# The FFN gate of a two-group trunk layer is summed on VectorE inside the first down pass

## The chip, the cores and the metric

The kernel runs on one core of one Trainium2 chip. The metric is the device time of one execution in microseconds; the median of three runs is compared. Engines: TensorE (PE; its weight loads are PEld), VectorE (DVE), ScalarE (ACT), GpSimd (POOL), SyncE (SP, which issues most loads).

## The reference

Two request groups, a prompt of 128 tokens and a sample of 512, share the weights of one trunk layer of width 1024. In short:

```python
mod = silu(cond) @ ada_w + ada_b          # six vectors of 1024 per group: sh1, sc1, gt1, sh2, sc2, gt2
h = rms_norm(x, norm_g[0]) * (1 + sc1) + sh1
y = mixer_sublayer(h)                     # input projection, four mixers, output projection
x = x + gt1 * rms_norm(y, norm_g[1])
h = rms_norm(x, norm_g[2]) * (1 + sc2) + sh2
a = dwconv_centred(h @ ffn_up, ffn_conv)  # 2 x 2816 channels, width 3
val, gate = split(a, 2)
y = (silu(gate) * val) @ ffn_down
x = x + gt2 * rms_norm(y, norm_g[3])
```

The change concerns `gt2`: for each group, 1024 columns, each a sum over the 1024 entries of `silu(cond)` times a column of `ada_w`. It is needed only in the last line.

## The kernel before

All 640 tokens (5 tiles of 128) go through together. Every large product is made in split form: a weight `RAW` is split into a rounded high half `WHI` (ScalarE, L777 or L969 in the up loop) and the rest `WLO` (VectorE, L1016 or L1425), the activation likewise, and three products are added. Weights come as units of 512 KB through a ring of four slots (`RING = 4`); the load of unit n waits for the use of unit n-4, SP issues them in order (L545 waits, L555 issues; L591 in the up loop). A planner fixes the order of units, and for each step how many units may be split ahead (`AHEAD = 3`, `goal`). A raw unit (`ada`) is not split: it is read as it is.

The output projection and the down projection (L1689) run in two passes over their weight chunks: three token tiles, then two. The down projection has 22 chunks (`FT`), each of 128 rows of `ffn_down`. A chunk's part of the activation is split into `ASHI` (ScalarE, L900) and `ASLO` (VectorE, L1340), three buffers deep. `ASHI` shares its place with `UP`, so ScalarE waits for the last product of the up stage first. The steps of each stage stand in `PLAN_OUT` and `PLAN_DOWN`; each engine walks the same list in its own order of instructions. `epi` is the epilogue of a token tile, `nrm` its second norm, `tr` its transpose (L1717) and the scaled copies to `HT2` (L781, L1404), `hi` and `lo` its two halves (L960, L1412).

The up stage is a loop of 11 turns of four tiles of 128 channels (L1515): ScalarE copies a tile to `UP` (L975), VectorE makes the convolution (L1433, L1437), ScalarE the SiLU (L979), VectorE the product `ACTF` (L1442).

The modulation vectors are made in pieces of 512 columns. Pieces 10 and 11 are the FFN gate. A piece has two steps. `ada`: 8 blocks of the raw weight times `COND` (the four-column SiLU of the condition) on TensorE (L1471, 16 instructions), four rows by 512 out, which VectorE copies to `MODROW` (L1054). `p2`: two matmuls with `SELHL` spread the rows of the two groups over all 128 partitions (L1504, 4 instructions), and VectorE adds the bias and multiplies with the norm weight (L1067, L1072), both of which GpSimd loads as broadcast rows (`BG`, L663 and L665) once the piece before is done. Piece 10 stood in `PLAN_OUT` between the transposes of token tiles 2 and 3, its `p2` at the end of it; piece 11 stood ahead of the first down chunk, its `p2` two chunks later. The up loop splits three units ahead of itself, so the first three units of piece 11 were split there too, though nothing read the halves.

## Time and the profile before

| | us |
|---|---|
| median of 3 runs | 900.6 (899.08 to 902.37) |
| profiled execution | 900.11 |
| its span | 898.4 |
| TensorE busy | 839.8 |
| VectorE busy | 528.2 |
| ScalarE busy | 350.4 |

The span runs from the first to the last instruction of the profile. Busy times of engines overlap each other. All other times below are counted from the start of the span.

### The profile page before, as it was taken

To read this page: it belongs to the slowest core of one execution; us is meant where nothing else is said; L and a number is where in the kernel's file an instruction comes from. 1 tells how busy PE (TensorE), PEld (TensorE's weight loads), DVE (VectorE), ACT (ScalarE), POOL (GpSimd) and SP (SyncE) were. 2 spreads that over 40 slices of the span, in tenths; PEclk is the share of its full clock that TensorE was granted. 3 is DMA by queue.
4 is the path that set the end of the run, shared out by engine and by line. 5 is a ranking of instruction groups with operands and counts; after the bars stand their busy time and mean duration, and the time that the engine had idled before them with its cause. 6 is when DMAs were issued, how large, how long until landed. Compare 5 with 4: busy or idle time off the path is not lost.

```text
span 898.4 us, 13013 instructions
## 1 busy us (share of the span) xinstructions
PE 839.8 (93%) x4891; PEld 738.5 (82%) x4891; DVE 528.2 (59%) x763; ACT 350.4 (39%) x555; POOL 84.8 (9%) x118
## 2 busy tenths in 40 slices
PE   2779989989999999989999999999999999999996
PEld 1569978878875678766999999999999967888785
DVE  2872285776656574778655555555556555434854
ACT  3782341321111043666344342443424433334642
POOL 2630023111110002631000000000000000000000
PEclk8879988998979899999999999999999999999999
DMA  9863116483433258436322313223132144333562
GB/s 293 269 187 95 47 53 168 132 138 106 129 94 110 68 169 269 156 96 179 103 71 70 92 49 93 70 70 88 52 93 70 47 146 158 117 123 111 192 203 96
DMA packets 99950, 109.54 MB, mean 122 GB/s; under 512 B 6999, under 2 KB 79863, under 8 KB 99655
## 3 DMA queue, kind: packets, MB, share of 16 engines
q1 hardware_dynamic: 94103, 95.77, 34.9%
q0 software_dynamic: 3952, 11.53, 5.0%
q10 hardware_dynamic: 1856, 1.71, 0.6%
q8 instruction: 25, 0.41, 0.2%
q14 instruction: 14, 0.11, 0.0%
HBM read 106.19 MB, written 2.82 MB: 121 GB/s over the span
## 4 chain that ended last, share of the span: by engine, by line
PE 81%; DVE 7%; DMA 4%; ACT 3%; issue 3%; SPq 1%; DVEq 0%; ACTq 0%
PE PAIR L1515 48%; PE PAIR L1689 21%; DMA RAW<-in_ada_w_dram 3%; PE PAIR L1646 2%; PE PAIR L1651 2%; PE PAIR L1525 2%; DVE WLO L1016 1%; PE PAIR L1486 1%; ACT WHI L777 1%; PE PAIR L1471 1%; PE PAIR L1660 1%; DMA RAW<-in_w_in_dram 1%; PE PAIR L1628 1%; PE PAIR L1504 1%; PE PAIR L1496 1%
## 5 line engine op out<-in xcount | busy, mean ns | idle before, releaser
L1515 PE MATMUL PAIR<-Hhi,WHI 128*128 128x320 f32 x960 | 227.2, 316 | 8.2 <-DVE SA L1177 3.7
L1515 PE MATMUL PAIR<-Hlo,WHI 128*128 128x320 f32 x960 | 225.1, 314 | 0.0
L1515 PE MATMUL PAIR<-Hhi,WLO 128*128 128x320 f32 x960 | 224.5, 313 | 0.0
L1016 DVE TENSOR_TENSOR WLO<-RAW,WHI 128x1024 fp32r<-128x1024 f32 (+1 forms) x115 | 142.2, 1247 | 57.7 <-ACT WHI L777 57.2
L1515 PEld LDWEIGHTS PAIR<-Hhi,WHI 128*128 128x128 f32 x960 | 164.4, 192 | 10.5 <-issue 6.3
L1515 PEld LDWEIGHTS PAIR<-Hlo,WHI 128*128 128x128 f32 x960 | 164.9, 192 | 0.0
L1515 PEld LDWEIGHTS PAIR<-Hhi,WLO 128*128 128x128 f32 x960 | 164.4, 191 | 0.0
L777 ACT ACTIVATE WHI<-RAW 128x1024 fp32r<-128x1024 f32 (+1 forms) x115 | 118.7, 1048 | 33.9 <-DMA RAW<-in_ada_w_dram 15.5
L1689 PE MATMUL PAIR<-WHI,ASHI 128*128 128x512 f32 x300 | 94.8, 397 | 4.9 <-DVE ASLO L1340 3.9
L1689 PE MATMUL PAIR<-WLO,ASHI 128*128 128x512 f32 x300 | 94.8, 397 | 0.0
L1689 PE MATMUL PAIR<-WHI,ASLO 128*128 128x512 f32 x300 | 94.7, 397 | 0.0
L975 ACT ACTIVATE UP<-PAIR 128x128 f32<-128x128 f32 x132 | 36.5, 350 | 139.6 <-PE PAIR L1515 139.6
L1437 DVE SCALAR_TENSOR_TENSOR CV<-UP,FW,CV 128x642 f32<-128x642 f32 x88 | 78.2, 888 | 12.9 <-DVE CV L1433 1.7
L1433 DVE TENSOR_SCALAR CV<-UP,FW 128x642 f32<-128x642 f32 x44 | 24.5, 556 | 88.0 <-ACT UP L975 86.9
L1689 PEld LDWEIGHTS PAIR<-WHI,ASHI 128*128 128x128 f32 x300 | 56.1, 189 | 20.2 <-issue 5.4
L1689 PEld LDWEIGHTS PAIR<-WLO,ASHI 128*128 128x128 f32 x300 | 56.9, 190 | 13.6
L1689 PEld LDWEIGHTS PAIR<-WHI,ASLO 128*128 128x128 f32 x300 | 56.6, 189 | 13.3
L1425 DVE TENSOR_TENSOR WLO<-RAW,WHI 128x1024 fp32r<-128x1024 f32 x44 | 53.8, 1223 | 14.7 <-ACT WHI L969 14.4
L900 ACT ACTIVATE ASHI<-ACTF 128x386 fp32r<-128x386 f32 (+1 forms) x44 | 20.4, 470 | 78.4 <-PE PAIR L1689 78.4
L1486 PE MATMUL PAIR<-WHI,CONDHL 128*128 128x256 f32 (+1 forms) x96 | 34.6, 383 | 15.1 <-DVE WLO L1016 11.9
L1340 DVE TENSOR_TENSOR ASLO<-ACTF,ASHI 128x386 fp32r<-128x386 f32 (+1 forms) x44 | 21.4, 492 | 43.8 <-ACT ASHI L900 43.8
L969 ACT ACTIVATE WHI<-RAW 128x1024 fp32r<-128x1024 f32 x44 | 46.8, 1062 | 0.1
(210 smaller groups left out, 857.8 us busy)
## 6 DMA issues: line engine op xcount, KB each, us to landing
RAW<-in_ada_w_dram SPq DMA_DIRECT2D x48, 512.0 KB, 4.7
RAW<-in_ffn_up_dram SPq DMA_DIRECT2D x44, 512.0 KB, 3.7
RAW<-in_ffn_down_dram SPq DMA_DIRECT2D x44, 512.0 KB, 3.4
RAW<-in_w_in_dram SPq DMA_DIRECT2D x20, 512.0 KB, 5.1
RAW<-in_w_out_dram SPq DMA_DIRECT2D x16, 512.0 KB, 5.1
XE<-max_rows POOLq DMA_DIRECT2D x10, 256.0 KB, 4.6
WE<-weight_rows POOLq DMA_DIRECT2D x20, 128.0 KB, 3.7
out_dram<-X SPq DMA_DIRECT2D x5, 512.0 KB, 5.7
```

Of the source, the lines that this page charges most:

```text
L777: act.activation(WHI[:, u % RING, 0:width(u)], RAW[:, u % RING, 0:width(u)], ACT.Copy)\
L900: act.activation(ASHI[:, m % 3, 0:w], src, ACT.Copy).then_inc(act_hi, 1)
L969: act.activation(WHI[:, u % RING, 0:D], RAW[:, u % RING, 0:D], ACT.Copy).then_inc(hi_split, 1)
L975: last = act.activation(UP[:, q, r, o:o + b - a], PAIR[pair][:, a:b], ACT.Copy)
L1016: dve.tensor_tensor(WLO[:, u % RING, 0:w], RAW[:, u % RING, 0:w], WHI[:, u % RING, 0:w].bitcast(F32), ALU.subtract).then_inc(lo_split, 1)
L1340: dve.tensor_tensor(ASLO[:, m % 3, 0:w], src, ASHI[:, m % 3, 0:w].bitcast(F32), ALU.subtract)\
L1425: dve.tensor_tensor(WLO[:, u % RING, 0:D], RAW[:, u % RING, 0:D], WHI[:, u % RING, 0:D].bitcast(F32), ALU.subtract).then_inc(lo_split, 1)
L1433: dve.tensor_scalar(CV[:, q, r, :], UP[:, q, r, 0:AW], FW[:, 0, bass.ds(f, 1)], None, ALU.mult)\
L1437: dve.scalar_tensor_tensor(out=CV[:, q, r, :], in0=UP[:, q, r, k:k + AW], scalar=FW[:, k, bass.ds(f, 1)], in1=CV[:, q, r, :], op0=ALU.mult ...
L1486: last = pe.matmul(t[:, 0:w], CONDHL[:, c:c + P], part[:, u % RING, w * k:w * k + w], start=(q == 0 and k == 0 and part is WHI), stop=(q = ...
L1515: last = pe.matmul(t[:, 512 * half:512 * half + HALF], w[:, n_or_slot, cols(k)], h[:, k, HALF * half:HALF * half + HALF], start=(k == 0 an ...
L1689: last = pe.matmul(t[:, c0:c0 + 512], a[:, m % 3, o:o + P], w[:, u % RING, c0:c0 + 512], start=(k == 0 and n == 0), stop=(k == last_k and ...
```

## The change

The products of pieces 10 and 11 with `COND` on TensorE are gone, and so are their steps `ada`. In their place are eight steps `ga`, one ahead of each of the chunks 3 to 10 of the first down pass. Each reads one raw unit of 512 KB (the same units as before) and VectorE multiplies its rows with the condition per partition and adds them in `GATE`: four operations of 128 x 512. After chunk 10 (piece 10) and chunk 12 (piece 11) TensorE adds the partitions with a matrix of ones, two matmuls a piece (`gate_total`), in the step `p2`; VectorE's part of `p2` is as it was. The out stage has no gate steps left, no raw unit lies around the up loop, and the split ahead of the loop is moved in front of it on both engines. The planner's goals follow from the new list of units. GpSimd's loads of the rows for pieces 10 and 11 stand where they stood in its own order, the second after piece 10 is done.

```diff
@@ -91,12 +91,14 @@
 PLAN_OUT = (k_steps(0, KC) + [("epi", 0)] + B_OUT[0:1] + [("epi", 1), ("nrm", 0)] + B_OUT[1:2] + [("nrm", 1)]
             + B_OUT[2:3] + [("tr", 0), ("epi", 2)] + B_OUT[3:4] + [("hi", 0), ("lo", 0)] + B_OUT[4:5]
             + [("nrm", 2)] + B_OUT[5:6] + [("tr", 1), ("hi", 1)] + B_OUT[6:]
-            + [("lo", 1), ("epi", 3), ("epi", 4), ("nrm", 3), ("nrm", 4), ("tr", 2), ("hi", 2), ("ada", 10), ("tr", 3),
-               ("hi", 3), ("lo", 2), ("tr", 4), ("hi", 4), ("lo", 3), ("lo", 4), ("p2", 10)])
+            + [("lo", 1), ("epi", 3), ("epi", 4), ("nrm", 3), ("nrm", 4), ("tr", 2), ("hi", 2), ("tr", 3),
+               ("hi", 3), ("lo", 2), ("tr", 4), ("hi", 4), ("lo", 3), ("lo", 4)])
 OUT_PAIR = {("out", "tr", 0): 1, ("out", "tr", 1): 2, ("out", "tr", 2): 1, ("out", "tr", 3): 0, ("out", "tr", 4): 3,
-            ("out", "ada", 10): 2, ("out", "p2", 10): 2, ("down", "ada", 11): 0, ("down", "p2", 11): 0}
+            ("down", "p2", 10): 0, ("down", "p2", 11): 0}
 A_DOWN = k_steps(0, FT)
-PLAN_DOWN = ([("ada", 11)] + A_DOWN[0:2] + [("p2", 11)] + A_DOWN[2:] + [("epi", 0)]
+GATE_DOWN = [("ga", 10 + n // 4, n % 4) for n in range(8)]
+PLAN_DOWN = (A_DOWN[0:3] + [x for n in range(8) for x in (GATE_DOWN[n], A_DOWN[n + 3])] + [("p2", 10)] + A_DOWN[11:13]
+             + [("p2", 11)] + A_DOWN[13:] + [("epi", 0)]
              + B_DOWN[0:1] + [("epi", 1)] + B_DOWN[1:2] + [("epi", 2)] + B_DOWN[2:] + [("epi", 3), ("epi", 4)])
 
 
@@ -125,16 +127,14 @@
     for s in PLAN_OUT:
         if s[0] in ("k", "k2"):
             units += [("out", OUT_ORDER[n]) for n in k_chunks(s)]
-        elif s[0] == "ada":
-            units += [("ada", s[1], q) for q in range(4)]
         upto[("out",) + s] = len(units)
     up0 = len(units)
     units += [("up", n) for n in range(2 * FT)]
     for s in PLAN_DOWN:
         if s[0] in ("k", "k2"):
             units += [("down", n) for n in k_chunks(s)]
-        elif s[0] == "ada":
-            units += [("ada", s[1], q) for q in range(4)]
+        elif s[0] == "ga":
+            units.append(s)
         upto[("down",) + s] = len(units)
     return units, upto, up0
 
@@ -172,7 +172,7 @@
             if s[0] == "k" and s[2] == 0:
                 for g in PASS_TILES[s[1]]:
                     use((stage, "epi", g), PASS_PAIR[stage][g], 1)
-            elif s[0] in ("tr", "ada", "p2"):
+            elif s[0] in ("tr", "p2"):
                 use((stage,) + s, OUT_PAIR[(stage,) + s], readers.get(s[0], 1))
     return out
 
@@ -342,7 +342,7 @@
         pool_made = sem("pool_made")
         vlink, alink = sem("vlink"), sem("alink")
         cond_in, cond_silu, cond_split = sem("cond_in"), sem("cond_silu"), sem("cond_split")
-        n0_set = sem("n0_set")
+        n0_set, gate_sum = sem("n0_set"), sem("gate_sum")
         x_pos, x_sq, x_root, x_normed = sem("x_pos"), sem("x_sq"), sem("x_root"), sem("x_normed")
         h_act, h_dve = sem("h_act"), sem("h_dve")
         mod1, mod2, h_hi, h_lo = sem("mod1"), sem("mod2"), sem("h_hi"), sem("h_lo")
@@ -406,12 +406,12 @@
             return SLOT if UNITS[n][0] == "vg" else D
 
         def raw_unit(n):
-            return UNITS[n][0] == "ada"
+            return UNITS[n][0] in ("ada", "ga")
+
+        assert not any(raw_unit(UP0 + 2 * FT + n) for n in range(AHEAD))
 
         def is_split(n):
-
-
-            return not raw_unit(n) or 0 <= n - UP0 - 2 * FT < AHEAD
+            return not raw_unit(n)
 
 
         splits_to = [sum(is_split(m) for m in range(n)) for n in range(NU + 1)]
@@ -429,7 +429,7 @@
 
 
         ALL = [("", s) for s in PLAN] + [("out", s) for s in PLAN_OUT] + [("up", None)] + [("down", s) for s in PLAN_DOWN]
-        release, goal, n_ada, n_chunk, pos = {}, {}, 0, 0, 0
+        release, goal, n_ada, n_gate, n_chunk, pos = {}, {}, 0, 0, 0, 0
         for at_, (stage, s) in enumerate(ALL):
             key = s if stage == "" else (stage,) + (s or ())
             if stage == "up":
@@ -440,7 +440,10 @@
                 goal[at_] = pos
                 continue
             end = UPTO[key]
-            if s[0] in ("ada", "ad"):
+            if s[0] == "ga":
+                n_gate += 1
+                release[pos] = (gate_sum, 4 * n_gate, at_)
+            elif s[0] in ("ada", "ad"):
                 for q in range(pos, end - 1):
                     n_ada += 1
                     release[q] = (ada_used, n_ada, at_)
@@ -464,7 +467,7 @@
                 continue
             key = s if stage == "" else (stage,) + s
             n = UPTO[key]
-            if stage and s[0] not in ("k", "k2") and key != ("down", "ada", 11):
+            if stage and s[0] not in ("k", "k2"):
                 goal[at_] = goal[at_ - 1]
                 continue
             while n < NU and n < UPTO[key] + AHEAD:
@@ -515,7 +518,7 @@
         @block.sync
         def _(sp):
             def source(u):
-                if u[0] == "ada":
+                if u[0] in ("ada", "ga"):
                     _, p, q = u
                     return [(0, 2, 512, ada_v[:, 2 * q:2 * q + 2, 512 * p:512 * p + 512])]
                 if u[0] == "ad":
@@ -959,6 +962,7 @@
                     wait_copied(act, ("out", "tr", g))
                     act.activation(Hhi[:, :, cols(g)], HT2[:, g % 2, :, :], ACT.Copy).then_inc(n_hi, 1)
 
+            split_to(UP0 + AHEAD)
             with act.Fori(0, LOOPS) as i:
                 for s in range(RING):
                     u = UP0 + s + AHEAD
@@ -979,13 +983,11 @@
                         act.activation(CV[:, q, 1, :], CV[:, q, 1, :], ACT.Silu).then_inc(silu_out, 1)
             split[0] += 2 * FT
 
-            split_to(UP0 + 2 * FT + 5)
+            split_to(UP0 + 2 * FT + AHEAD)
 
             act.wait_ge(ff_out, FT + 1)
             for at_, s in enumerate(PLAN_DOWN, UP_STEP + 1):
-                if s == ("ada", 11):
-                    chunks_to(2 * KC + 3)
-                elif s[0] in ("k", "k2"):
+                if s[0] in ("k", "k2"):
                     chunks_to(chunk_limit("down", s))
                 split_to(goal[at_])
                 if s[0] == "epi":
@@ -1056,6 +1058,25 @@
 
             def ada(key, p):
                 take_rows(key, 512, key[:-2] + ("p2", p))
+
+            n_part = [0]
+
+            def gate_part(p, q, u):
+
+                dve.wait_ge(raw_in[u % RING], raw_count(u))
+                c0 = 512 * (p % 2)
+                for k in range(2):
+                    for group in range(2):
+                        total, w = GATE[:, group, c0:c0 + 512], COND[:, 2 * q + k, 2 * group:2 * group + 1]
+                        part = RAW[:, u % RING, 512 * k:512 * k + 512]
+                        if q == 0 and k == 0:
+                            ins = dve.tensor_scalar(total, part, w, None, ALU.mult)
+                        else:
+                            dve.wait_ge(gate_sum, n_part[0] - 1)
+                            ins = dve.scalar_tensor_tensor(out=total, in0=part, scalar=w, in1=total,
+                                                           op0=ALU.mult, op1=ALU.add)
+                        ins.then_inc(gate_sum, 1)
+                        n_part[0] += 1
 
             def piece2(key, p):
 
@@ -1411,13 +1432,10 @@
                     dve.wait_ge(n_hi, g + 1)
                     dve.tensor_tensor(Hlo[:, :, cols(g)], HT2[:, g % 2, :, :], Hhi[:, :, cols(g)].bitcast(F32), ALU.subtract)\
                         .then_inc(n_lo, 1)
-                elif s[0] == "ada":
-                    ada(("out",) + s, s[1])
-                elif s[0] == "p2":
-                    piece2(("out",) + s, s[1])
 
             base, per = n_link[0], 2 * RING
             split_base = splits_to[UP0 + AHEAD]
+            split_to(UP0 + AHEAD)
             with dve.Fori(0, LOOPS) as i:
                 for s in range(RING):
                     u = UP0 + s + AHEAD
@@ -1443,16 +1461,14 @@
                                           ALU.mult).then_inc(ff_out, 1)
             n_link[0] += LOOPS * per
             split[0] += 2 * FT
-            split_to(UP0 + 2 * FT + 5)
+            split_to(UP0 + 2 * FT + AHEAD)
 
             for at_, s in enumerate(PLAN_DOWN, UP_STEP + 1):
-                if s == ("ada", 11):
-                    chunks_to(2 * KC + 3)
-                elif s[0] in ("k", "k2"):
+                if s[0] in ("k", "k2"):
                     chunks_to(chunk_limit("down", s))
                 split_to(goal[at_])
-                if s[0] == "ada":
-                    ada(("down",) + s, s[1])
+                if s[0] == "ga":
+                    gate_part(s[1], s[2], UPTO[("down",) + s] - 1)
                 elif s[0] == "p2":
                     piece2(("down",) + s, s[1])
                 elif s[0] == "epi":
@@ -1502,6 +1518,16 @@
                 t = wait_free(pe, key)
                 for group in range(2):
                     last = pe.matmul(t[:, 512 * group:512 * group + 512], SELHL[:, group, :], MODROW[:, :],
+                                     start=True, stop=True)
+                last.then_inc(filled[USE[key][0]], 1)
+
+            def gate_total(key, p):
+
+                pe.wait_ge(gate_sum, 16 * (p - 9))
+                t = wait_free(pe, key)
+                c0 = 512 * (p % 2)
+                for group in range(2):
+                    last = pe.matmul(t[:, 512 * group:512 * group + 512], ONES[:, :], GATE[:, group, c0:c0 + 512],
                                      start=True, stop=True)
                 last.then_inc(filled[USE[key][0]], 1)
 
@@ -1716,11 +1742,6 @@
                     for k in range(KC):
                         last = pe.transpose(t[:, cols(k)], XN2[:, g % 2, cols(k)], IDENT[:, :])
                     last.then_inc(filled[USE[key][0]], 1)
-                elif s[0] == "ada":
-                    ada(("out",) + s, UPTO[("out",) + s] - 4)
-                elif s[0] == "p2":
-                    piece2(("out",) + s, ("out", "ada", s[1]))
-
 
             for half in range(2):
                 pe.wait_ge(n_lo, (3, TILES)[half])
@@ -1744,10 +1765,8 @@
             for s in PLAN_DOWN:
                 if s[0] in ("k", "k2"):
                     chunks("down", s)
-                elif s[0] == "ada":
-                    ada(("down",) + s, UPTO[("down",) + s] - 4)
                 elif s[0] == "p2":
-                    piece2(("down",) + s, ("down", "ada", s[1]))
+                    gate_total(("down",) + s, s[1])
 
 
 # ---- launch: one core; inputs and outputs as the reference has them ----
```

## Rows read from the trace of the kernel before

**Rows 1.** The page, section 1: busy us, share of the span, instructions.

```profile
PE 839.8 (93%) x4891; PEld 738.5 (82%) x4891; DVE 528.2 (59%) x763; ACT 350.4 (39%) x555; POOL 84.8 (9%) x118
```

**Rows 2.** The chain that ended last, 340 to 460: start us, us, what.

```profile
403.40 6.96 PE PAIR L1471 x16
...
413.92 1.15 DVE WLO L1016
...
415.15 44.88 PE PAIR L1515 x294
```

**Rows 3.** The same chain, 720 to 840.

```profile
726.68 1.82 PE PAIR L1471 x4
...
728.58 3.17 DMA RAW<-in_ffn_down_dram
...
734.66 8.60 PE PAIR L1689 x36
743.26 1.91 PE PAIR L1504 x4
745.17 83.94 PE PAIR L1689 x360
```

**Rows 4.** Timeline of DVE, 398 to 420: start us, us, what.

```profile
408.59 0.75 DVE L1394 TENSOR_SCALAR XN<-X,STAT 128x1024 f32<-128x1024 f32 x1
409.26 1.36 DVE L1404 TENSOR_SCALAR HT<-PAIR,AMOD,MODC 128x128 f32<-128x128 f32 x4
410.54 0.67 DVE L1054 COPY MODROW<-PAIR 4x512 f32<-4x512 f32 x1
411.42 1.37 DVE L1404 TENSOR_SCALAR HT<-PAIR,AMOD,MODC 128x128 f32<-128x128 f32 x4 [0.21 <-PE PAIR L1717]
```

**Rows 5.** Timeline of ACT, 398 to 420.

```profile
399.78 1.02 ACT L927 ACTIVATE JUNK<-PAIR 128x1024 bf16<-128x1024 f32 x1 [0.18 <-PE PAIR L1689]
...
410.65 1.06 ACT L960 ACTIVATE Hhi<-HT 128x1024 fp32r<-128x1024 f32 x1 [0.90 <-DVE HT L1404]
```

**Rows 6.** Stretches: us, busy of each engine, then PE clock, DMA share, GB/s.

```profile
28.00:32.00 4.00, 3.58 (x11) 2.46 (x9) 3.93 (x9) 3.73 (x6) 0.10 (x1) 0.68 0.85 251
387.90:391.50 3.60, 0.03 (x2) 0.03 (x1) 3.60 (x3) 2.96 (x7) 2.96 (x1) 1.00 0.04 17
392.40:395.90 3.50, 3.50 (x10) 2.60 (x9) 2.72 (x6) 0.00 (x0) 0.00 (x0) 0.51 0.54 156
416.30:419.70 3.40, 3.40 (x15) 3.40 (x15) 3.30 (x4) 3.35 (x7) 0.00 (x0) 0.50 0.53 154
726.70:730.00 3.30, 3.30 (x8) 0.61 (x7) 1.94 (x3) 0.83 (x3) 0.00 (x0) 1.00 0.12 37
```

**Rows 7.** The chain that ended last, 440 to 900.

```profile
439.95 286.73 PE PAIR L1515 x1955
```

**Rows 8.** Timeline of DVE, 712 to 770.

```profile
731.30 0.83 DVE L1442 TENSOR_TENSOR ACTF<-CV 128x642 f32 x1 [0.91 <-ACT CV L979]
...
745.21 1.29 DVE L1067 TENSOR_TENSOR GATE<-PAIR,BG 128x512 f32<-128x512 f32 x2 [1.27 <-PE PAIR L1504]
...
754.33 0.56 DVE L1340 TENSOR_TENSOR ASLO<-ACTF,ASHI 128x386 fp32r<-128x386 f32 x1 [2.00 <-ACT ASHI L900]
```

**Rows 9.** Timeline of ACT, 712 to 770.

```profile
753.77 0.53 ACT L900 ACTIVATE ASHI<-ACTF 128x386 fp32r<-128x386 f32 x1 [2.70 <-PE PAIR L1689]
```

**Rows 10.** The page, section 5: busy us, mean ns, idle before.

```profile
L1437 DVE SCALAR_TENSOR_TENSOR CV<-UP,FW,CV 128x642 f32<-128x642 f32 x88 | 78.2, 888 | 12.9 <-DVE CV L1433 1.7
```

**Rows 11.** Tile GATE: duration ns min/median/max, first and last start us.

```profile
L1372 DVE SCALAR_TENSOR_TENSOR T<-PAIR,STAT,GATE x10: 1283/1284/1285, 369.6 to 892.8; 128x1024 f32<-128x1024 f32 x10
```

**Rows 12.** Tile RAW, 735 to 829: landings of its loads.

```profile
DMA to landing us min/median/max: 3.0/3.2/5.5
```

**Rows 13.** DMA issues, 728 to 734: count, KB each, median us to landing.

```profile
RAW<-in_ffn_down_dram SPq DMA_DIRECT2D x4, 512.0 KB, 4.3
```

**Rows 14.** Tile BG: landings of its loads.

```profile
DMA to landing us min/median/max: 3.5/4.5/9.7
```

## The prediction

> **What bounds the kernel now.** I read the page first: TensorE is busy 93% of the span, VectorE 59%, ScalarE 39% [rows 1]. So the change matters where it touches TensorE's path, or makes another engine late for it. These shares are averages, so I went to the chain of waits at the two places that the diff touches.
>
> At the end of the output projection the chain holds TensorE's 16 thin products of gate piece 10 (6.96 us); at its end stands VectorE's low half of the first up weight, and only then comes the first up matmul, at 415.15 [rows 2]. Between the up loop and the down projection it holds thin products of piece 11 from 726.68, the landing of the first down chunk and its split, and the first down matmul at 734.66; two steps later come the 1.91 us that spread piece 11 [rows 3]. From there TensorE runs at full pace. The question is what each thin stretch really held up.
>
> **Start of the up projection.** Removed here: 16 thin products, the copy to MODROW, 4 spreading matmuls, 4 gate operations of VectorE and four raw loads. TensorE's 6.96 us do not come back whole. VectorE writes the last normed tile at 408.59 and scales tile 2 from 409.26, back to back; only the MODROW copy (0.67) and 0.21 us of waiting for the delayed transpose lie between that and tile 3's scaled copies at 411.42 [rows 4]. Without them tile 3 is scaled 0.9 us sooner. Its low half also needs ScalarE's high half of tile 2, 1.06 us long, which waits for VectorE's part of tile 2 [rows 5].
>
> Moved here: with the gate's four ring slots gone, the up weights load where the gate's did. The planner now splits up unit 0 in the step of chunk 5 and up unit 1 in the step of chunks 6 and 7. Unit 0 fits in idle time. Unit 1's high half (1.04) lands in front of the square of token tile 3, which started at 399.78 after 0.18 us of idling [rows 5]; ScalarE is free from about 399.5, so the square moves to 400.5, 0.7 later. VectorE's low half of unit 1 ends at about 401.8, inside that delay. So the chain shifts by +0.7: tile 2 is scaled from 409.9 to 411.2, its high half ends at 412.4, tile 2's low half (1.2) at 413.65, and TensorE starts at 413.75, since unit 0 is split already. Against 415.15 that is **−1.4**. If unit 1's load came late, ScalarE would hold the whole chain up and the term would shrink to about 0; if its split cost nothing, −1.9.
>
> The clock: TensorE will be idle or nearly so from 403.4 to 413.75. Before, the granted clock was at its lower level (0.50 of 2.4 GHz) from 416.3 to 419.7, after a thin stretch [rows 6]. The chain's 294 up matmuls from 415.15 took 44.88 us [rows 2]; at the pace of the 1955 after them, 0.147 us [rows 7], they would take 43.1, so those 3.4 us lost 1.7, half of themselves. After the longer idle I expect 4 us at the lower level, which lose 2.0, so **+0.3**, between −1.7 (no drop) and +1.7 (6.8 us). The head of the kernel bears that out: the clock is still low after 28, with a mean of 0.68 in the four microseconds to 32, so until about 30.6, though TensorE is at work for most of them [rows 6].
>
> **End of the up loop.** Here 7 us of thin products lie after the last up matmul. But the first down matmul needs the last activation: after the last up matmul come ScalarE's copy, VectorE's three taps and the SiLU, and the product starts at 731.30 and takes 0.83 [rows 8]. Only after it may ScalarE write ASHI. Then come 0.53 (ASHI, [rows 9]) and 0.56 (ASLO, [rows 8]) with small gaps: start at 733.45. The three splits of the loop's last turns, spent on raw units before, now prepare chunks 0 to 2, so no weight is waited for. Gain 734.66 − 733.45 = **−1.2**, not 7; TensorE stands idle 6.7 us in its place.
>
> That idle has a price. At 387.9 TensorE stood still for 3.6 us, and from 392.4 to 395.9 it ran at 0.51 of its clock; through the thin products of 726.7 to 730 the clock stayed at 1.00 [rows 6]. I take 4 us at the lower level, half of them lost: **+2.0**, between 0 (it holds) and 3.4. A rule of the Trainium skill speaks against the change in the same way: TensorE: Matmul & The Clock Gate, section HAM oscillation, has a kernel whose gaps between bursts of matmuls drop the clock, so that each next burst starts cold. By it the term stands; without it, it is 0.
>
> **The gate inside the first down pass.** A chunk step is 18 matmuls, 83.94 / 20 = 4.2 us [rows 3]. Piece 11's spread stays; piece 10's moves here from a place where it lay under VectorE's chain: **+1.9**. The full 128 rows should not cost more, as the thin products have them (6.96 us for 16, 0.44 each) and the 4-row spread takes 0.48 each [rows 2, 3].
>
> VectorE's part: 32 operations of 512 columns. A scalar-tensor-tensor takes 0.888 at 642 columns [rows 10] and 1.284 at 1024 [rows 11], so 1.04 ns per column and 0.75 at 512; operations that wait for nothing overlap by 0.08 (two gate operations of 0.69 in 1.29 [rows 8]), so 0.67, and a part of four takes 2.7 us (2.6 if it is like those two, 3.6 if each waits for the last). With ASLO 0.48 and WLO 1.14 a step holds 4.3 us of VectorE for 4.2 of TensorE. That alone the lead of the ring hides.
>
> The loads are what is late next. From chunk 3 to 10 the ring of four slots alternates gate and down units, so down weights use two slots. SP issues in order: the load of gate part n waits for part n−2's sum, and the load of chunk n+3 is queued behind it. Then come ScalarE's split of chunk n+3, VectorE's, and part n. One such loop serves two steps: 0.1 issue + 4.5 landing of the second of two loads + 1.05 + 0.05 + 1.25 + 2.7 = 9.65 us, for 8.4 us of TensorE. The landing is 3.0 to 5.5 with a median of 3.2 where loads come singly [rows 12], and 4.3 in the median where they queue, at the start of down [rows 13]; I take 4.5. In time from the last activation (732.1 before): TensorE starts at 1.3, ends chunk 2 at 1.3 + 12.6 + 2.0 = 15.9; VectorE then does ASLO 5 and WLO 4 (till 18.7, as ScalarE comes first) and part 1 (till 21.4). Two loops later part 5 ends at 40.7, and the low half of chunk 10 is done 6.95 later, at 47.65. TensorE would want it at 1.3 + 10 × 4.2 + 2.0 = 45.3. So it waits **+2.4** in all over chunks 6 to 10. With landings of 3.2 the wait is 0 (each of the three is 1.3 shorter); with 5.5 it is 5.4; parts of 3.6 us add 1.8. The Trainium skill (DMA: Bandwidth & Descriptors, section Queues, rings and completion order) says that an engine's ring is consumed in order, which is the queueing assumed; did the two loads run side by side, the wait would be 0.
>
> The norm and bias rows for piece 11 are loaded only when piece 10 is done. VectorE stops at piece 11 until they land (3.5 to 9.7, median 4.5 [rows 14]), with chunk 15's ASLO queued behind. By the same count VectorE delivers that at about 19.4 us after the end of chunk 10, and TensorE wants it at 20.6: 0, up to 4.0 at the longest landing. Pass two and the epilogues are unchanged.
>
> **Sum.** −1.4 + 0.3 − 1.2 + 2.0 + 1.9 + 2.4 = +4.0 on a span of 898.4: 902.4. The profiled execution took 900.11, so 1.7 lie around the span; the median, 900.6, is 0.5 above it. Predicted median: 904.6.
>
> **Rivals.**
> - *The loads keep up* (landings near 3.2): no stall in down, sum +1.6, 902.2. For it: the median of single landings. Against: two loads are issued together each time.
> - *The clock holds through the idle*: −1.7 and 0 for its two terms, sum 0, 900.6. Against: it fell after 3.6 us of idle.
> - *The raw products come off the path whole*: TensorE saves 2 × 6.96 and pays 1.9, 888.6. This needs VectorE's and ScalarE's chains to have been done before the products were; it decides if the first up matmul starts before 410 and the first down matmul before 728. Against: the last normed tile and the last activation [rows 4, 8] come later than that. Half of it would already be faster.
> - *The gate starves the pass*: landings of 5.5, or the rows of piece 11 at 9.7: +3 to +6 more, 907.6 to 910.6.
>
> **From these to the numbers.** About 0.3% (2.7 us) is what a measurement of this kernel tells from no change. Chances: my forecast 0.50 (its own range 902.5 to 907), loads keep up 0.18, clock holds 0.10, products off the path (whole or half) 0.09, starved 0.13. Faster than 897.9: 0.09. Within 897.9 to 903.3: the cases at 902.2 and 900.6 and a small part of the forecast, 0.34. Slower: 0.57. The range goes from 900.6 to 909.4, which leaves out the faster case and the end of the starved one.
>
> **What would show it.** The first up matmul about 1.4 us sooner, with the clock low after it; an idle of 6.7 us before the first down matmul, and low clock for some 4 us after it; waits of TensorE for WLO in chunks 6 to 10 of 2.4 us in all, released by ScalarE's split after a landing; gate operations of 0.75 us; 4 matmuls of 1.9 us after chunk 10. The prediction fails if the gate's loads land within 3.2 us, if VectorE's operations take much over 0.75, or if the thin products hid less than I read.

## The result, and the profile after

| | before | after |
|---|---|---|
| median of 9 runs each, us | 900.6 (897.56 to 902.37) | 906.47 (904.35 to 908.53) |
| profiled execution, us | 900.11 | 904.56 |
| its span, us | 898.4 | 902.8 |

The change makes the kernel slower: ratio 1.0068, interval [1.005, 1.0086], some 6 us. The prediction was 904.6, in a range of 900.6 to 909.4. The execution that was profiled is among the fastest of the nine, so the traces explain 4.4 us of the 5.9.

The page, section 1, of the changed kernel:

```profile
PE 827.5 (92%) x4859; PEld 736.1 (82%) x4859; DVE 543.2 (60%) x790; ACT 348.0 (39%) x552; POOL 85.6 (9%) x118
```

Against [rows 1] TensorE works 12.3 us less and VectorE 15 us more, and the kernel still takes longer: busy time says nothing about where the path goes. In the changed kernel the up matmul is L1541, the down matmul L1715, the spread of the gate L1530, and VectorE's gate sums are L1073 and L1076. Its chain of waits, 413 to 740 (start us, us, what), to be held against [rows 2, 7]:

```profile
413.96 310.01 PE PAIR L1541 x2112
```

The first up matmul comes at 413.96, not 415.15, and the 2112 up matmuls end at 723.97. Those of before ran from 415.15 to 726.68. The chain in the first down pass, 728 to 800:

```profile
730.67 15.50 PE PAIR L1715 x54
...
751.60 0.38 SPq L558
...
752.07 4.72 DMA RAW<-in_ffn_down_dram
...
756.82 1.07 ACT WHI L780
...
761.04 0.76 DVE GATE L1076
...
761.82 0.38 SPq L558
...
762.29 4.80 DMA RAW<-in_ffn_down_dram
...
779.64 4.45 PE PAIR L1715 x18
784.10 1.72 PE PAIR L1530 x4
```

Here is the loop that the prediction drew: a gate part ends (761.80), SP issues two loads (761.82, 762.29), the second one, a down chunk, lands 4.8 us later, ScalarE and VectorE split it, and only then comes the next gate part but one. One round, from 751.60 to 761.82, takes 10.2 us. TensorE's waits of over 0.1 us, 380 to 890 (us in total, times, longest):

```profile
PE PAIR L1715 <- DVE ASLO L1361: 10.6, 3, 6.7
PE PAIR L1743 <- DVE XN L1415: 7.0, 2, 6.5
PE PAIR L1715 <- DVE WLO L1018: 3.5, 3, 1.6
PE PAIR L1541 <- ACT HT L784: 1.5, 1, 1.5
```

The waits for ASLO are 3.6 us at 386.9 (as before), 6.7 at the end of the up loop and 0.3 before the second pass. The wait of 6.5 us for XN lies from 402.4 to 408.9, ahead of the last 16 transposes (L1743), where the thin products stood before. The 3.5 us for WLO in three waits are new.

The difference of the two profiled executions, by stretches between the same instructions:

| stretch | before | after | difference |
|---|---|---|---|
| start to TensorE's resumption at chunk 5 of the out stage | 391.50 | 390.50 | −1.00 |
| to the first up matmul | 23.65 | 23.46 | −0.19 |
| the up matmuls | 311.53 | 310.01 | −1.52 |
| last up matmul to first down matmul | 7.98 | 6.70 | −1.28 |
| first down pass | 94.45 | 102.90 | +8.45 |
| second pass and the end | 69.26 | 69.26 | 0.00 |

TensorE's path up to the first line's end is the same in both kernels; only what SP loads just before it differs. So I take the 1.00 for scatter of the head: in the traces of the ten kernels below this moment lies between 388.9 and 392.7.

### The profile page after: what moved, and what is told of

Read it like the earlier page. It is cut to its first block, busy times and chain, and to the rows that moved or that the text cites. A ratio compares the mean times of both kernels' runs of the same rounds, so it can differ in the third digit from the quotient of the medians.

```text
span 902.8 us, 12944 instructions
## 1 busy us (share of the span) xinstructions
PE 827.5 (92%) x4859; PEld 736.1 (82%) x4859; DVE 543.2 (60%) x790; ACT 348.0 (39%) x552; POOL 85.6 (9%) x118
## 4 chain that ended last, share of the span: by engine, by line
PE 75%; DVE 9%; DMA 6%; issue 5%; ACT 4%; SPq 0%; DVEq 0%; ACTq 0%
PE PAIR L1541 47%; PE PAIR L1715 17%; DMA RAW<-in_ada_w_dram 3%; PE PAIR L1672 2%; PE PAIR L1502 2%; PE PAIR L1677 2%; PE PAIR L1551 2%; ACT WHI L780 2%; DMA RAW<-in_ffn_down_dram 2%; DVE WLO L1018 2%; DMA RAW<-in_w_in_dram 1%; PE PAIR L1686 1%; DVE T L1393 1%; PE PAIR L1654 1%; DVE GATE L1076 1%
## 5 line engine op out<-in xcount | busy, mean ns | idle before, releaser
L1541 PE MATMUL PAIR<-Hhi,WHI 128*128 128x320 f32 x960 | 226.1, 314 | 8.7 <-DVE SA L1198 3.8
L1541 PE MATMUL PAIR<-Hlo,WHI 128*128 128x320 f32 x960 | 224.2, 313 | 0.0
L1541 PE MATMUL PAIR<-Hhi,WLO 128*128 128x320 f32 x960 | 223.6, 312 | 0.0
L1541 PEld LDWEIGHTS PAIR<-Hhi,WHI 128*128 128x128 f32 x960 | 163.4, 191 | 10.4 <-issue 4.5
L1541 PEld LDWEIGHTS PAIR<-Hlo,WHI 128*128 128x128 f32 x960 | 164.0, 191 | 0.0
L1541 PEld LDWEIGHTS PAIR<-Hhi,WLO 128*128 128x128 f32 x960 | 163.6, 191 | 0.0
L780 ACT ACTIVATE WHI<-RAW 128x1024 fp32r<-128x1024 f32 (+1 forms) x112 | 115.9, 1049 | 47.8 <-DMA RAW<-in_ffn_down_dram 18.5
L1715 PE MATMUL PAIR<-WHI,ASHI 128*128 128x512 f32 x300 | 97.2, 406 | 14.1 <-DVE ASLO L1361 10.6
L1715 PE MATMUL PAIR<-WLO,ASHI 128*128 128x512 f32 x300 | 95.5, 400 | 0.0
L1715 PE MATMUL PAIR<-WHI,ASLO 128*128 128x512 f32 x300 | 95.4, 399 | 0.0
L1715 PEld LDWEIGHTS PAIR<-WHI,ASHI 128*128 128x128 f32 x300 | 56.5, 191 | 30.4 <-issue 12.6
L1715 PEld LDWEIGHTS PAIR<-WLO,ASHI 128*128 128x128 f32 x300 | 57.3, 191 | 13.8
L1715 PEld LDWEIGHTS PAIR<-WHI,ASLO 128*128 128x128 f32 x300 | 57.3, 191 | 13.6
L666 POOL DMA_DIRECT2D BG<-in_norm_g_dram x4 | 2.3, 582 | 406.2 <-DVE GATE L1093 406.2
```

Of the source, the lines that this page charges most:

```text
L780: act.activation(WHI[:, u % RING, 0:width(u)], RAW[:, u % RING, 0:width(u)], ACT.Copy)\
L1541: last = pe.matmul(t[:, 512 * half:512 * half + HALF], w[:, n_or_slot, cols(k)], h[:, k, HALF * half:HALF * half + HALF], start=(k == 0 an ...
L1715: last = pe.matmul(t[:, c0:c0 + 512], a[:, m % 3, o:o + P], w[:, u % RING, c0:c0 + 512], start=(k == 0 and n == 0), stop=(k == last_k and ...
```

## The experiments

Each is compared with the kernel before on the same chip. The changed kernel was not timed again beside them (its ratio is 1.0068, [1.005, 1.0086]), so a difference of two medians spans two sittings, in which the kernel before itself had medians from 899.64 to 900.85. Differences of traces are the surer ones. Three dots in a fence mark lines left out.

| run | median, us | ratio to before | interval |
|---|---|---|---|
| no gate loads | 901.32 | 1.0012 | [0.9984, 1.0039] |
| spaced gate parts | 912.1 | 1.012 | [1.0096, 1.0145] |
| idle filled | 903.96 | 1.0041 | [1.0019, 1.0064] |
| late split of up unit 1 | 904.44 | 1.0028 | [1.0003, 1.0052] |
| gate loads in a buffer of their own | 900.82 | 1.0002 | [0.9984, 1.0019] |
| own buffer, idle filled, late split | 897.23 | 0.9975 | [0.9953, 0.9997] |
| early chunks | 897.33 | 0.9972 | [0.9955, 0.9989] |
| early chunks, own buffer, late split | 892.77 | 0.9915 | [0.9889, 0.994] |
| gate loads issued by GpSimd | 901.07 | 1.0019 | [0.9997, 1.0041] |
| kernel before, short products | 901.24 | 1.0019 | [0.9997, 1.004] |

**No gate loads.** The theory: the loop through the loads makes TensorE wait. The rival: VectorE's added work does.

```diff
-        elif s[0] == "ga":
-            units.append(s)
...
-                dve.wait_ge(raw_in[u % RING], raw_count(u))
...
-                        part = RAW[:, u % RING, 512 * k:512 * k + 512]
+                        part = Hlo[:, 2 * q + k, 0:512].bitcast(F32)
```

> The changed kernel with the eight gate loads and their ring units left out: VectorE does the same 32 operations in the same steps, but on rows of Hlo that lie still in this stage, so the gate's value is not the reference's. The ring then holds down chunks only. Queue theory (the second of two loads, behind a slot that waits for the gate sum, is late): TensorE's waits for WLO in the first down pass, 3.5 us in the changed kernel, go to under 0.3, and the pass ends 3.5 to 4 us sooner: ratio to the kernel before about 1.0025. Rival (VectorE's own work, 4.3 to 4.5 us a step against 4.2, is what is late): the waits stay at 2 us or more, ratio 1.006.

Its chain (this kernel's down matmul is L1709, its spread L1524):

```profile
732.29 48.95 PE PAIR L1709 x198
781.24 1.72 PE PAIR L1524 x4
```

198 matmuls (chunks 0 to 10) without a gap; the same stretch, from the first down matmul to the spread at 784.10, took 53.4 us in the changed kernel and takes 48.95 here. VectorE does all 32 operations. The rival falls: the lead of the ring hides VectorE's work. In time the kernel is at 1.0012, where 1.0025 was expected.

**Spaced gate parts.** The theory was that a loop serving more steps would fit.

```diff
-PLAN_DOWN = (A_DOWN[0:3] + [x for n in range(8) for x in (GATE_DOWN[n], A_DOWN[n + 3])] + [("p2", 10)] + A_DOWN[11:13]
-             + [("p2", 11)] + A_DOWN[13:] + [("epi", 0)]
+PLAN_DOWN = (A_DOWN[0:3] + [x for n in range(8) for x in [GATE_DOWN[n]] + A_DOWN[3 + 2 * n:5 + 2 * n]
+                            + ([("p2", 10)] if n == 4 else [])]
+             + [("p2", 11)] + A_DOWN[19:] + [("epi", 0)]
```

> The changed kernel with one gate part for every second chunk (chunks 3 to 18), the spread of piece 10 after chunk 12 and that of piece 11 after chunk 18. All loads and all work are kept. Queue theory: the loop through the slots (10.2 us) now serves four steps of TensorE (16.8 us), so the waits for WLO of 3.5 us vanish: ratio about 1.0025. Rival (gate loads cost bandwidth or VectorE time wherever they stand): at least 2 of the 3.5 us stay.

It became slower still, by 5.6 us in the medians and 4.7 by the ratios (1.012 against 1.0068). The expectation was wrong, and the chain of this run shows why:

```profile
745.78 3.82 DMA RAW<-in_ffn_down_dram
749.62 1.07 ACT WHI L781
...
752.33 1.22 DVE WLO L1019
...
755.45 0.76 DVE GATE L1077
756.23 3.73 DMA RAW<-in_ffn_down_dram
```

The round is as long as before (745.78 to 756.23, 10.45 us) and still serves two steps. Two chunks to a gate part make a period of three units in a ring of four slots, so the slot that gate part n frees is filled by chunk 5+2n. The planner has that chunk split ahead in the step of chunk 3+2n, which on VectorE stands before gate part n+1. The loop is now closed by the slot: part n, load, split, part n+1. It lasts for 16 chunks and not for 8, and the waits for WLO grow to 8.8 us. The longest, 4.9 us up to 806.6, drops the clock too: it is at 0.50 from 803.8 to 810.5. I had counted loads for each step and had not followed which unit inherits which slot.

**Idle filled.**

```diff
+            t = wait_free(pe, ("down", "p2", 10))
+            for n in range(27):
+                pe.matmul(t[:, 512 * (n % 2):512 * (n % 2) + 512], Hhi[:, 0, 0:P], Hhi[:, 1, 0:512],
+                          start=True, stop=True)
             for s in PLAN_DOWN:
```

> The changed kernel with 27 matmuls of 128 x 512 on Hhi into the free pair 0 (their result is never read) between the last up matmul and the first down matmul, 6.3 us of work in the idle of 6.7. Clock theory (the idle drops the granted clock, and the first 54 down matmuls take 15.5 us where 12.6 are due): the clock stays at 1.00, the first down matmul starts no later, 2.9 us less: ratio about 1.0036. Rival (the first down matmuls are slow for a reason of their own, such as the first touch of the chunk buffers): no change, 1.007, or slower by what the fill overruns.

The chain (L1767 is the fill):

```profile
726.11 6.14 PE PAIR L1767 x27
...
732.82 12.80 PE PAIR L1715 x54
```

The same 54 down matmuls take 12.80 us and not 15.50, and start 6.71 us after the last up matmul, as they did without the fill. The clock stays at its full level (the stretch from the first of them; us, busy of each engine, PE clock, DMA share, GB/s):

```profile
732.82:738.00 5.18, 5.18 (x23) 4.21 (x24) 1.02 (x3) 0.88 (x3) 0.00 (x0) 1.00 0.00 0
```

So work that nobody reads saves 2.7 us in the trace: the clock is what the idle costs. The medians give 2.5 us, with intervals that overlap ([1.0019, 1.0064] and [1.005, 1.0086]); the same step with the gate's loads out of the way is 48.89 us for 198 matmuls unfilled and 46.27 filled, 2.6 less (the own buffer and the first combination below).

**Late split of up unit 1.**

```diff
+        for at_ in range(len(PLAN), UP_STEP - 1):
+            goal[at_] = min(goal[at_], UP0 + 1)
         goal[UP_STEP - 1] = UP0 + AHEAD
```

> The changed kernel with up unit 1 split where the kernel before split it (around the last transposes) and not ahead of the epilogue of token tile 3. In the changed kernel ScalarE's high half (1.0 us) and VectorE's low half (2.65 us, beside a GpSimd operation) hold back that epilogue: from the resumption of TensorE at chunk 5 to VectorE's reciprocal it is 11.7 us against 9.8 before. Theory: that distance is again 9.8, and the first up matmul comes 0.8 to 1.5 us sooner (ScalarE's and VectorE's splits now stand behind tile 3's copies): ratio about 1.0055. Rival (the transposes at the low clock set the start of the up stage): the start does not move, 1.007.

Two lines of its chain:

```profile
389.87 5.41 PE PAIR L1717 x12
...
412.46 311.41 PE PAIR L1543 x2112
```

From TensorE's resumption to VectorE's reciprocal of tile 3 it is now 10.65 us (to 400.52) and not 11.68. The 12 matmuls of chunk 5 spent longer at the low clock in this execution (5.41 us; 4.58 in the kernel before); less that difference it is the 9.8 of the kernel before, and in the two combinations below, with the same late split, it is 9.8 and 9.9. From the reciprocal to the first up matmul it is 11.9 us here, 11.8 in the changed kernel and 13.8 before. So the theory holds: the early split costs 1.8 ahead of the epilogue and gives back next to nothing behind it. In all, the first up matmul comes 22.59 us after the resumption and not 23.46, 0.9 sooner (1.7 without the slow matmuls of chunk 5). But this execution has the low clock at the start of the up stage again (311.4 us for the up matmuls instead of 310.0), and those 1.4 us take more back than the 0.9. By the medians the kernel is 2 us faster than the changed one, with intervals that overlap, so what the late split gains in time is not settled by this run.

**Gate loads in a buffer of their own.** GpSimd loads all eight units after the last up matmul into the space of Hhi and Hlo.

```diff
+        GRAW, _ = at("GRAW", [P, 8, D], F32, h_at)
...
+            last_up = USE[("up", RING - 1)]
+            pool.wait_ge(filled[last_up[0]], last_up[1] + LOOPS - 1)
+            for n in range(8):
+                p, q = 10 + n // 4, n % 4
+                pool.dma_start(GRAW[:, n, :].rearrange("p (a b) -> p a b", a=2),
+                               ada_v[:, 2 * q:2 * q + 2, 512 * p:512 * p + 512]).then_inc(graw_in[n], 16)
```

> The changed kernel with the eight gate loads taken out of the ring: GpSimd issues them after the last up matmul into the space of Hhi and Hlo, which lie still by then. VectorE's gate parts stay where they are. Nothing ties a down chunk's load to a gate sum any more. Loop theory (a slot that a gate part frees is refilled by a down chunk whose split stands ahead of the next gate part on VectorE, a closed loop of 10.2 us for two steps): the waits for WLO (3.5 us) vanish although the same bytes are loaded, as they did with no loads at all: first down pass as long as there, ratio about 1.0025. Rival (the gate's 4 MB compete with the chunks for the DMA engines): waits of 1 us or more stay.

No wait for WLO is left: chunks 0 to 10 take 48.89 us. The gate's bytes are the same, but they do not move in the same stretch: GpSimd issues all eight loads from 725.5 to 731.4 and none takes over 11.8 us to land, so they are in before the first gate sum at 745.8. So this run opens the loop but does not yet rule out bandwidth; the next one does.

**Gate loads issued by GpSimd.** This tells apart the two ways in which the loop could close: the slots and their conditions stay, only SP's order is gone. The part shown is SP's; GpSimd gets the same loads with the same waits.

```diff
             for n in range(UP0 + 2 * FT, NU):
-                load(n)
+                if UNITS[n][0] != "ga":
+                    load(n)
```

> The changed kernel with the gate units in the same ring slots, loaded under the same conditions, but issued by GpSimd and not by SP. If the loop closes through SP's order (the load of chunk n+3 stands behind a load that waits for gate sum n-2), the waits for WLO of 3.5 us in the first down pass vanish, since chunk n+3 then waits for its own slot alone: ratio about 1.002. Rival (the scarcity of slots, two for the down weights instead of four, is enough for the waits): they stay at 2 us or more, ratio 1.006.

The chain of its first down pass (L1727), and its down loads, 735 to 800 (count, KB each, median us to landing):

```profile
730.20 48.87 PE PAIR L1727 x198
```

```profile
RAW<-in_ffn_down_dram SPq DMA_DIRECT2D x15, 512.0 KB, 4.6
```

The waits are gone although a down load still takes 4.6 us to land. Six of the gate's loads run in the same 65 us, 4.3 us each. So in this order of units neither the two slots, nor the length of a landing, nor the gate's bytes cost anything. What costs is that SP, an engine with one order, sits on a wait for a gate sum with a chunk's load behind it.

**Kernel before, short products.** The reverse test of the boundary: take TensorE's work away there and nothing else.

```diff
+                    n = 16 if key == ("down", "ada", 11) else 512
                     for k in range(2):
-                        last = pe.matmul(t[0:4, 0:512], COND[:, 2 * q + k, :], RAW[:, u % RING, 512 * k:512 * k + 512],
+                        last = pe.matmul(t[0:4, 0:n], COND[:, 2 * q + k, :], RAW[:, u % RING, 512 * k:512 * k + n],
```

> The kernel before, with the 16 thin products of piece 11 at the end of the up loop cut from 512 columns to 16 (the rest of the piece is not computed), so that about 6 us of TensorE's work at that place are gone and nothing else changes. Theory (they only cover the wait for the last activation): the first down matmul starts about 1 us sooner, the granted clock falls in the idle, and the 54 matmuls after it take 2.9 us more: the kernel gets 1 to 2 us slower, ratio about 1.002. Rival (the products are on the path): 6 us faster, ratio 0.993.

The timeline of its TensorE (start us, us, engine, line, op, count, and the idle before it):

```profile
725.35 0.56 PE L1472 MATMUL PAIR<-RAW,COND 128*4 128x16 f32 x16
732.67 1.19 PE L1690 MATMUL PAIR<-WHI,ASHI 128*128 128x512 f32 x2 [6.77 <-DVE ASLO L1340]
733.66 1.05 PE L1690 MATMUL PAIR<-WHI,ASLO 128*128 128x512 f32 x2
734.52 1.05 PE L1690 MATMUL PAIR<-WLO,ASHI 128*128 128x512 f32 x2
...
736.40 0.63 PE L1690 MATMUL PAIR<-WLO,ASHI 128*128 128x512 f32 x2
736.87 0.62 PE L1690 MATMUL PAIR<-WHI,ASHI 128*128 128x512 f32 x2
```

The 16 products (L1472) are down to 0.56 us and the first down matmul waits 6.8 us for ASLO instead. Matmuls come in pairs of 0.85 us at first, then of 0.47. Six microseconds of TensorE's work are gone, and the kernel is not faster (1.0019, interval 0.9997 to 1.004): the rival's 0.993 is out, while the slowing by 1 to 2 us that was expected is not told apart from none. In the trace the first down matmul comes 7.24 us after the last up matmul, not 7.98, and the first pass takes 2.9 us more than before, as expected of the clock, but not in one piece. The 36 matmuls ahead of the spread lose 1.3 (9.93 for 8.60), and then the clock falls a second time, behind the spread, though TensorE had not idled:

```profile
740.00:745.80 5.80, 5.80 (x22) 3.57 (x21) 2.44 (x3) 1.47 (x2) 0.00 (x0) 1.00 0.46 170
745.90:749.20 3.30, 3.30 (x9) 2.55 (x9) 2.96 (x4) 0.00 (x0) 0.00 (x0) 0.50 0.00 0
```

The kernel before has the same spread (1.91 us, four rows as stationary operand) at that place and keeps its clock there. Why it fell here is open.

**Early chunks.** If the wait is for the last activation, start with chunks that do not need it. ScalarE and VectorE leave the up loop's last turn out of the loop, and split chunks 0 and 1 ahead of it into the space of GATE.

```diff
+        EHI, e1 = at("EHI", [P, 2, 392], F32R, gate_at)
+        ELO, _ = at("ELO", [P, 2, 392], F32R, e1)
...
+            with act.Fori(0, LOOPS - 1) as i:
+                up_turn(i)
+            act.wait_ge(ff_out, 3)
+            chunks_to(2 * KC + 2)
+            up_turn(LOOPS - 1)
```

> The changed kernel with chunks 0 and 1 of the first down pass split before the last turn of the up loop, into the space of GATE (free until its first sum), so that the first down matmul needs only weights and halves that are ready. Theory (the idle of 6.7 us is the wait for the last activation, through ScalarE's order and ASHI's place over UP): TensorE goes from the last up matmul to the first down matmul without a wait, and the clock stays up: -6.7 and -2.9 of which the loads' loop may take back 1 to 2, as TensorE reaches the alternating chunks sooner: 898 to 900, ratio 0.997 to 0.999. Rival (the weights' split or something else is just as late): an idle of 3 us or more stays.

The chain (down L1735):

```profile
723.37 12.78 PE PAIR L1735 x54
```

From the last up matmul (722.37) to the first down matmul it is 1.0 us, a wait for the copy of the last up tile, whose pair the pass needs. The 54 matmuls take 12.78. The waits for WLO stay, 3.6 us, as the loop is as it was.

**The combinations.** Both take the own buffer and the late split; the first fills the idle, the second has the early chunks and so no idle to fill.

> Gate loads outside the ring, the 27 idle-filling matmuls, and the late split of up unit 1, together. If the three causes add up: 906.5 - 4.0 - 2.7 - 0.9 = 898.9, ratio 0.998. If one of them only hid another, 901 or more.

> Early chunks, gate loads outside the ring and the late split of up unit 1, together: no idle at the boundary, full clock, no waits for WLO. 906.5 - 6.7 - 2.9 - 4.0 - 0.9 = 892, ratio 0.9905; it should beat both kernels. If VectorE's 4.3 us a step now binds, since the lead of the boundary is gone, some 1 to 2 us come back as waits for WLO or ASLO.

The chain of the second one, and TensorE's waits, 700 to 850:

```profile
724.03 46.25 PE PAIR L1742 x198
```

```profile
PE PAIR L1742 <- ACT UP L993: 1.0, 1, 1.0
PE PAIR L1742 <- DVE ASLO L1382: 0.3, 1, 0.3
```

Of the changed kernel's 906.5, 13.7 us are gone, and the kernel before is beaten by 0.85% (0.9915). The causes add up within the noise (the intervals reach some 2 us to either side): against the sum, 892, it is 0.8 us off, and the filled one, 897.23, beats its sum of 898.9 by 1.7. VectorE's 4.3 us a step did not bind, even with the lead of the boundary gone.

## Why the prediction was right, and where it was off

**The clock at the start of the up stage** is the step of it that failed. The prediction put 4 us at the lower level there, +0.3; the profiled execution has none. The stretches (us, busy of each engine, PE clock, DMA share, GB/s), to be held against [rows 6]:

```profile
407.00:410.50 3.50, 1.56 (x8) 1.59 (x9) 3.12 (x7) 2.84 (x7) 0.63 (x1) 0.50 0.00 0
410.50:413.90 3.40, 2.01 (x10) 1.69 (x8) 3.28 (x8) 2.50 (x6) 0.00 (x0) 0.74 0.01 2
413.96:417.00 3.04, 3.04 (x21) 3.04 (x22) 2.45 (x5) 3.01 (x6) 0.00 (x0) 1.00 0.03 5
727.00:730.60 3.60, 0.00 (x0) 0.00 (x0) 2.09 (x4) 1.89 (x4) 0.00 (x0) 0.50 0.00 0
730.67:734.00 3.33, 3.33 (x8) 2.65 (x9) 0.84 (x2) 0.13 (x1) 0.00 (x0) 0.50 0.02 5
734.00:737.80 3.80, 3.80 (x12) 3.01 (x12) 0.00 (x0) 0.00 (x0) 0.00 (x0) 0.66 0.00 0
```

And from the kernel before, the stretch from its first up matmul:

```profile
415.15:416.30 1.15, 1.15 (x8) 1.15 (x9) 1.15 (x5) 1.15 (x2) 0.00 (x0) 1.00 0.01 2
```

The clock did fall in the idle (0.50 from 407), but it rose again while TensorE did no more than 16 transposes, before the first up matmul. Before, it was at the full level at that point and fell 1.1 us later. So the term is −1.5 instead of +0.3, near the −1.7 of the rival in which the clock holds, though it did not hold. It is no single case, but no fixed one either: of the seven profiled kernels with this order ahead of the up stage, six took 310.0 us for the up matmuls and one (the spaced one) 311.4; of the three with the late split, one took 310.1 and two 311.4 and more; the two that still have the products and the spread there took 311.5. So the same work ahead of the stage left either outcome, and the term is uncertain by some 1.5 us from one execution to the next. I had argued from the length of the idle alone, as if the clock could only rise again under the up matmuls. What decides when it rises is open.

**The split of up unit 1** ahead of the epilogue was counted with 0.7; it cost 1.9: VectorE's reciprocal of tile 3 comes 11.7 us after TensorE's resumption at chunk 5, and came 9.8 after it before. ScalarE, GpSimd and VectorE between 398 and 413 (start us, us, engine, line, op; idle before), against [rows 4, 5]:

```profile
399.47 1.00 ACT L930 ACTIVATE JUNK<-PAIR 128x1024 bf16<-128x1024 f32 x1
...
412.33 1.49 ACT L784 ACTIVATE HT<-PAIR,MODC,AMOD 128x128 f32<-128x128 f32 x4
```

```profile
398.76 2.41 POOL L741 TENSOR_TENSOR Hlo<-HT,Hhi 128x1024 fp32r<-128x1024 f32 x1 [8.69 <-ACT Hhi L963]
```

```profile
399.60 2.65 DVE L1018 TENSOR_TENSOR WLO<-RAW,WHI 128x1024 fp32r<-128x1024 f32 x1 [2.22 <-ACT WHI L780]
402.18 0.15 DVE L1390 RECIPROCAL STAT<-STAT 128x1 f32<-128x1 f32 x1
```

ScalarE's square of tile 3 comes 0.7 late, as worked out. But the low half of up unit 1 takes 2.65 us and not 1.22, because GpSimd's subtraction from SBUF runs beside it until 401.17. The Trainium skill (SBUF — State Buffer, section SBUF: two separate sides) says that VectorE and GpSimd lock one pair of ports against each other for a whole instruction when VectorE has two SBUF inputs and GpSimd reads SBUF; the trace agrees, with 1.4 us for the one that came second. The same thing stood in the trace before, where an ASLO took 2.58 us, and I had not carried it over to the operation that the plan now puts beside GpSimd. Also, the start of the up stage hung on ScalarE's copies of tile 3 (412.33 to 413.83), which wait behind the high half of tile 2 in its order. So the stretch gave 0.2 and not 1.4. (The prediction's own steps without the delay of 0.7 would have given 2.1, where it says 1.9.)

**The end of the up loop** was right: the last product and the ASLOs (VectorE)

```profile
728.58 0.83 DVE L1460 TENSOR_TENSOR ACTF<-CV 128x642 f32 x1 [0.91 <-ACT CV L983]
730.00 1.50 DVE L1361 TENSOR_TENSOR ASLO<-ACTF,ASHI 128x386 fp32r<-128x386 f32 x3 [0.59 <-ACT ASHI L903]
```

give a start at 730.67, 2.09 us after the product's start, where 2.15 was worked out; the gain is 1.28 (1.2 predicted), and the idle 6.70 (6.7).

**The clock after it** had the right mechanism and too small a size. TensorE, 728 to 745, in pairs of matmuls:

```profile
732.51 1.05 PE L1715 MATMUL PAIR<-WLO,ASHI 128*128 128x512 f32 x2
733.36 1.05 PE L1715 MATMUL PAIR<-WHI,ASHI 128*128 128x512 f32 x2
...
738.07 0.63 PE L1715 MATMUL PAIR<-WHI,ASLO 128*128 128x512 f32 x2
738.54 0.63 PE L1715 MATMUL PAIR<-WLO,ASHI 128*128 128x512 f32 x2
```

Pairs come 0.85 us apart until about 736.6, 5.9 us at the lower level, and then 0.47. The 54 matmuls of the chain take 15.50 us for the 12.6 due: 2.9, with 2.0 predicted inside bounds of 0 and 3.4. The filled variant shows that the price is the clock's but for 0.2. The Trainium skill (TensorE: Matmul & The Clock Gate, section HAM oscillation) tells of a kernel whose gaps drop the clock, so that the next burst of matmuls starts cold, and here the trace agrees.

**The gate's operations** were sized right. The tile GATE (ns min/median/max, first and last start):

```profile
L1076 DVE SCALAR_TENSOR_TENSOR GATE<-RAW,COND,GATE x28: 741/747/749, 743.8 to 783.8; 128x512 f32<-128x512 f32 x28
```

0.747 for the 0.75 worked out from 642 and 1024 columns, four of them in 2.73. The two spreads are 1.72 us each where the one before took 1.91: +1.5 in all, 1.9 predicted.

**The loop of the loads** was right in its place, order and cause, and shown by the runs with no loads and with another queue. Its round was 10.2 us for the 9.65 predicted, since SP takes 0.47 between its two issues and the second landing is 4.7 to 4.8, not 4.5 (the rival with landings near 3.2 is out). Hence 3.5 us of waits for 2.4. The 18 matmuls after a wait take 4.45 for 4.2, so the run without gate loads ends its first pass 4.5 us sooner, not 3.5. That the norm and bias rows of piece 11 would cost nothing was right: VectorE waited 1.8 us for them, TensorE did not.

**The sum.** In the profiled execution: head −1.0, start of up −0.2, clock of up −1.5, end of up −1.3, clock after it +2.9, spreads +1.5, loop +3.5, resumptions and rest of the first pass +0.5: +4.4. The prediction had +4.0, but with errors that cancel: 1.2 too much gained in front of the up stage, 1.8 too much lost to the clock there, and behind it 0.9 (clock) and 1.1 (loop) too little. So the mechanisms behind the up stage were right, and that the total came out so near is in part luck. That the median is 5.9 up and not 4.4 is in part the head's −1.0, which is scatter; the rest stays open.

## What to carry to other kernels

Before taking work off the busiest engine, ask what the next work on it waits for. Here 7 us of products covered a chain through two other engines; without them the engine waits as long, and its clock falls on top. The way out was to reorder the work behind the chain (start with what is ready, 9 us), not to lighten the engine.

When new loads are put into a shared ring, write down for each unit whose slot it takes, which wait stands in front of it in the issuing queue, and what the consumer does before the next one. If these close a loop, its length against the steps it serves gives the wait, and another queue or another buffer opens it.

## What the runs showed of the hardware beyond that

The granted clock stayed at 1.00 through 7 us of products with a stationary operand of only four columns (the kernel before, from 726.7 to the first down matmul), and with 16 columns moved instead of 512 it fell (TensorE idle for 6.8 us). It rose from 0.50 to 1.00 ahead of the first up matmul in the changed kernel, while TensorE did nothing but 16 transposes in 3.6 us after an idle of 6.5 us. And it could fall without any idle: in the kernel with the short products it was at 0.50 from 745.9 to 749.2, right behind the 1.91 us of the four-row spread.
